# A feed-forward norm whose square sum comes from three sums gathered in the output projection

## The chip, the core and the metric

One core of one Trainium2 chip runs the whole program. The metric is device time in microseconds (us) from launch to end. The engines are TensorE (PE in the profile, PEld for its weight loads), VectorE (DVE), ScalarE (ACT), GpSimd (POOL) and SyncE (SP, which here only issues transfers).

## The reference

The model is two layers of a diffusion backbone over 256 context tokens and 256 latent tokens, 1024 channels wide. What matters here is the end of the token mixer and the start of the feed-forward part of each layer:

```python
def rmsnorm(x, g):
    xf = x.astype(jnp.float32)
    y = xf * lax.rsqrt(jnp.mean(xf * xf, axis=-1, keepdims=True) + NORM_EPS)
    return (y * g.astype(jnp.float32)).astype(x.dtype)
...
        m_l = merge_branches(hl, (ya_l, yb_l, yc_l, yd_l), w_branch[l], w_gate[l], b_gate[l], w_o[l])
        xl = xl + mod_l[2] * rmsnorm(m_l, norm_mix_post[l])
        f_l = conv_ffn(modulate(rmsnorm(xl, norm_ffn_pre[l]), mod_l[3], mod_l[4]), ffn_up[l], ffn_conv[l], ffn_down[l])
```

`merge_branches` ends in a product with `w_o`; `conv_ffn` starts with a product with `ffn_up` (1024 to 5632). The modulation vectors `mod_l` are products of a conditioning vector with `ada_w`. In layer 0 the same is done for the context tokens, with modulation values of their own.

## The kernel before

**Layout.** Activations are kept channels on partitions, tokens on the free side: eight tiles `X[:, i, :]` of 128 channels by 512 tokens (layer 0; 256 in layer 1). Every large product runs in a split form: each fp32 weight block of 128 output channels (a half of a 1 MB `ring` slot of 256 columns) is split by ScalarE into a rounded high part `whi` (L931) and by VectorE into the rest `wlo` (L1366), and the activation likewise. `project` (L1929 to L1931) then makes one output tile of 128 x 512 with 8 x 3 matmuls: high x high, high x low, low x high. `split_until(n)` on either engine splits all halves up to number n; the weights of a tile are split about three tiles ahead (`SPLIT = 3`), in the stream of that engine's other work. SyncE fills the ring of three slots; a slot may be refilled once its two halves are split.

**Order.** There is no scheduler: each engine runs its own hand-ordered list and semaphores join them. PSUM has eight banks, given to the jobs of `job_list` in turn; a job waits until the job eight places before it has freed its bank.

**The stage in question.** In the gate stage four rounds (J = 0 to 3) multiply gates with the branch products (DVE L1818, L1821), and split the sum into `AR` (ACT L1295, DVE L1826). Then come the eight tiles of `w_o`. For each, ScalarE squares the PSUM tile into `SQB` (L904) and copies it to `OB` (L1303); VectorE adds up the squares (L1834). After the last tile:

1. `sum_squares(l, 1)`: TensorE multiplies the squares with a 128 x 128 matrix of ones (L1910), which sums over channels. An fp32 matmul is two instructions in the trace.
2. `norm_root`: ScalarE takes Ln (L910) and Exp (L913), which gives 1/rms in `rs`.
3. `residual`: VectorE scales all eight tiles of `OB` by `rs` (L1426) and adds them, times the gain `amod`, to `X` (L1432, two halves of 256 tokens, as latent and context tokens have different gains). ScalarE squares each new `X` tile (L904), TensorE sums them (L1910).
4. `norm_root` again (L910, L913), then `norm_apply` and `norm_finish`: VectorE multiplies `X` by the new root (L1418), ScalarE applies scale and shift in two halves (L960) and rounds to the high part `H2` (L966), VectorE makes the low part (L1405).
5. `project_first` (L1952 to L1954) runs the first three tiles of `ffn_up` abreast: for each of the first five `H2` tiles it runs all three output tiles, so that it can start when `H2` tile 0 is there; then it finishes each output tile with the `H2` tiles 5 to 7. The other 41 tiles of `ffn_up` go through `project`.

While the two norms run, TensorE is given four modulation blocks of the next layer as filler (`fill(("gap", l, 1))` and `(("gap", l, 2))`): `mod` products (L1976) whose rows ScalarE copies (L944) and `modt` transposes (L1984) that VectorE reads (L1377). Their 1 MB weights go through two buffers `gapbuf` (SP L674); the second pair is loaded when the first is used.

After each `ffn_up` tile ScalarE evacuates it (L1329), VectorE runs two convolution steps (L1863, L1865), ScalarE a Silu (L1334), GpSimd a product (L887).

The lines that keep the split ahead in this stage are, on ScalarE and VectorE (before):

```python
                    split_until(min(half_no(("wo", l, j)) + 1 + SPLIT, half_no(("up", l, 0, 0)) + SPLIT))
...
                        split_until(min(half_no(("up", l, j, g)) + 1 + SPLIT, half_no(("down", l, 0)) + SPLIT))
```

so at the end of the projection exactly the first three halves of `ffn_up` are split.

## Time and profile before

| | us |
|---|---|
| median of 3 runs | 1695.55 (1695.1 to 1696.14) |
| the profiled execution, its own time | 1692.54 |
| its span, first to last instruction | 1690.6 |
| TensorE busy | 1601.5 (95%) |
| VectorE busy | 894.9 (53%) |
| ScalarE busy | 773.6 (46%) |
| GpSimd busy | 302.9 (18%) |
| mean granted TensorE clock, share of full | 0.982 |

The span is 1.94 us less than the execution's own time, which holds what lies around it. The profiled execution is 3.0 us faster than the median of the three timed runs. The busy share of TensorE counts matmuls from start to modelled end, and says where the engine had none, not how fast it ran.

### The profile page before, as it was taken

What the parts mean: (1) busy time and instruction counts of PE and PEld (TensorE: products, weight loads), DVE (VectorE), ACT (ScalarE), POOL (GpSimd) and SP (SyncE); (2) the same over time, 40 slices, a digit from 0 to 9 for tenths busy, and PEclk for the clock granted to TensorE, in tenths of its full rate; (3) what the DMA queues carried; (4) which work ended last, traced back from release to release, by engine and by line L of the source; (5) the groups of instructions that cost most, each with busy time, mean ns of one, the idle gap of its engine ahead of it and who ended that gap; (6) DMA issues with size and microseconds to landing.
All of it is one profiled execution on the core that took longest, in us unless ns stands there. A gap on an engine that the chain in (4) does not pass through costs nothing.

```text
span 1690.6 us, 33036 instructions
## 1 busy us (share of the span) xinstructions
PE 1601.5 (95%) x14136; PEld 1312.3 (78%) x14136; DVE 894.9 (53%) x1438; ACT 773.6 (46%) x1279; POOL 302.9 (18%) x241
## 2 busy tenths in 40 slices
PE   6999999998899998999999998999988899999997
PEld 3788777777766675888888885987876789889997
DVE  3264455564344435555554225655676355667754
ACT  4332456473333235443443224524666444566652
POOL 0150235322100000122222000221442120012201
PEclk9999999998999999999999999999999999999999
DMA  9743234233852133233324434833423384544553
GB/s 336 185 158 100 96 107 154 73 131 103 276 194 87 63 125 100 75 100 100 100 88 84 114 107 150 254 124 107 132 68 127 77 286 165 198 166 166 181 172 116
DMA packets 230496, 234.41 MB, mean 139 GB/s; under 512 B 5904, under 2 KB 217232, under 8 KB 230352
## 3 DMA queue, kind: packets, MB, share of 16 engines
q1 hardware_dynamic: 210720, 190.09, 34.6%
q0 software_dynamic: 15024, 35.92, 7.8%
q10 hardware_dynamic: 4608, 6.29, 1.1%
q8 instruction: 113, 1.85, 0.4%
q14 instruction: 31, 0.25, 0.1%
HBM read 216.55 MB, written 15.73 MB: 137 GB/s over the span
## 4 chain that ended last, share of the span: by engine, by line
PE 70%; DVE 5%; issue 3%; ACT 2%; DMA 0%; POOL 0%; ACTq 0%; DVEq 0%; POOLq 0%
PE ps L1929 17%; PE ps L1930 17%; PE ps L1931 17%; PE ps L2319 5%; PE ps L2176 1%; PE ps L2164 1%; PE ps L1976 1%; PE ps L2216 1%; DVE X L1432 1%; DVE wlo L1366 1%; PE ps L1952 1%; PE ps L2138 1%; PE ps L1953 1%; PE ps L2127 1%; PE ps L1954 1%
## 5 line engine op out<-in xcount | busy, mean ns | idle before, releaser
L931 ACT ACTIVATE whi<-ring 128x1024 fp32r<-128x1024 f32 (+1 forms) x264 | 275.4, 1046 | 556.7 <-PE ps L1931 512.2
L1366 DVE TENSOR_TENSOR wlo<-ring,whi 128x1024 fp32r<-128x1024 f32 (+1 forms) x264 | 327.8, 1246 | 212.0 <-ACT whi L931 211.4
L1929 PE MATMUL ps<-H,whi 128*128 128x512 f32 (+1 forms) x656 | 220.6, 336 | 2.4 <-DVE wlo L1366 2.4
L1931 PE MATMUL ps<-H,wlo 128*128 128x512 f32 (+1 forms) x656 | 220.4, 336 | 0.0
L1930 PE MATMUL ps<-H,whi 128*128 128x512 f32 (+1 forms) x656 | 220.4, 336 | 0.0
L1929 PE MATMUL ps<-HR,whi 128*128 128x512 f32 (+1 forms) x568 | 203.1, 358 | 3.4 <-DVE wlo L1366 3.4
L1931 PE MATMUL ps<-HR,wlo 128*128 128x512 f32 (+1 forms) x568 | 199.0, 350 | 0.0
L1930 PE MATMUL ps<-HR,whi 128*128 128x512 f32 (+1 forms) x568 | 198.9, 350 | 0.0
L1929 PEld LDWEIGHTS ps<-H,whi 128*128 128x128 f32 x656 | 124.5, 190 | 15.7 <-issue 2.9
L1931 PEld LDWEIGHTS ps<-H,wlo 128*128 128x128 f32 x656 | 124.5, 190 | 12.9
L1930 PEld LDWEIGHTS ps<-H,whi 128*128 128x128 f32 x656 | 124.5, 190 | 12.6
L1929 PEld LDWEIGHTS ps<-HR,whi 128*128 128x128 f32 x568 | 108.1, 190 | 20.7 <-issue 7.1
L1930 PEld LDWEIGHTS ps<-HR,whi 128*128 128x128 f32 x568 | 108.3, 191 | 14.2 <-issue 1.0
L1931 PEld LDWEIGHTS ps<-HR,wlo 128*128 128x128 f32 x568 | 108.2, 191 | 14.1
L831 POOL TENSOR_SCALAR pr<-pr,stat 128x512 f32<-128x512 f32 (+1 forms) x48 | 72.2, 1516 | 237.3 <-DVE stat L1638 237.3
L1929 PE MATMUL ps<-UA,whi 128*128 128x512 f32 (+1 forms) x320 | 107.6, 336 | 0.0
L1931 PE MATMUL ps<-UA,wlo 128*128 128x512 f32 (+1 forms) x320 | 107.5, 336 | 0.0
L1930 PE MATMUL ps<-UA,whi 128*128 128x512 f32 (+1 forms) x320 | 107.5, 336 | 0.0
L887 POOL TENSOR_TENSOR CU<-CU,rs 128x512 f32<-128x512 f32 (+1 forms) x22 | 39.5, 1798 | 374.0 <-ACT rs L1334 374.0
L1929 PE MATMUL ps<-HG,whi 128*128 128x512 f32 (+1 forms) x256 | 92.3, 360 | 5.1 <-DVE YB L1776 5.1
L1930 PE MATMUL ps<-HG,whi 128*128 128x512 f32 (+1 forms) x256 | 87.8, 343 | 0.0
L1931 PE MATMUL ps<-HG,wlo 128*128 128x512 f32 (+1 forms) x256 | 87.7, 343 | 0.0
(319 smaller groups left out, 3010.9 us busy)
## 6 DMA issues: line engine op xcount, KB each, us to landing
ring<-in_ffn_up SPq DMA_DIRECT2D x44, 1024.0 KB, 5.0
ring<-in_w_gate SPq DMA_DIRECT2D x32, 1024.0 KB, 5.8
ring<-in_ada_w SPq DMA_DIRECT2D x32, 1024.0 KB, 5.2
ring<-in_w_in SPq DMA_DIRECT2D x24, 1024.0 KB, 6.7
ring<-in_ffn_down SPq DMA_DIRECT2D x32, 512.0 KB, 3.7
ada<-in_ada_w SPq DMA_DIRECT2D x8, 1024.0 KB, 11.6
WB<-in_w_branch POOLq DMA_DIRECT2D x8, 1024.0 KB, 7.7
ring<-in_w_o SPq DMA_DIRECT2D x8, 1024.0 KB, 5.1
```

What stands on the lines that cost most here:

```text
L831: pool.tensor_scalar(pr[:, u % 4, 0:nk], pr[:, u % 4, 0:nk], stat[:, 2, u % 4:u % 4 + 1], None, ALU.mult).then_inc(p_ready, 1)
L887: pool.tensor_tensor(u, u, (rs, rt)[j % 2][:, c0:c1], ALU.mult).then_inc(u_ready, 1)
L931: act.activation(whi[half_slot(m)][:, 0:kn, :], ring[:, SLOT[raw] % RING, 0:kn, P * half:P * half + P], ACT.Copy).then_inc(hi_done, 1)
L1366: dve.tensor_tensor(wlo[half_slot(m)][:, 0:kn, :], ring[:, SLOT[raw] % RING, 0:kn, P * half:P * half + P], whi[half_slot(m)][:, 0:kn, :].b ...
L1432: ins = dve.scalar_tensor_tensor(x, O[:, i - 1, 256 * s:256 * s + 256], amod[:, k, i - 1, s:s + 1], x, ALU.mult, ALU.add)
L1929: pe.matmul(o[:, c0:c1], hi[:, i, :], part(0, k), start=(k == 0), stop=False)
L1930: pe.matmul(o[:, c0:c1], hi[:, i, :], part(1, k), start=False, stop=False)
L1931: last = pe.matmul(o[:, c0:c1], lo[:, i, :], part(0, k), start=False, stop=(k == kn - 1))
L1952: pe.matmul(o, hi[:, k, :], part(0, k)[:, c0:c1], start=(k == 0), stop=False)
L1953: pe.matmul(o, hi[:, k, :], part(1, k)[:, c0:c1], start=False, stop=False)
L1954: last = pe.matmul(o, lo[:, k, :], part(0, k)[:, c0:c1], start=False, stop=(k == KT - 1))
L2319: last = pe.matmul(o[:, c0:c1], wb[:, 2 * i + k, P * (j % 2):P * (j % 2) + P], YB[:, 2 * i + k, c0:c1], start=(k == 0), stop=(k == 1))
```

## The change

Only layer 0 is changed (`FUSED = (0,)`). With O the projected tile times the modulation gain, and r1 the root of the first norm, the new x is x + r1 O, so the sum of its squares over channels is S(x^2) + 2 r1 S(x O) + r1^2 S(O^2). The three sums are gathered before r1 is known:

- In the rounds J = 2 and 3 of the gate stage ScalarE squares the eight `X` tiles and VectorE adds them up in `XX`.
- In the projection ScalarE makes, for each tile, the square of the raw tile, the tile times its gain (two halves) and the square of that; VectorE makes x O and adds all three up.
- TensorE sums over channels with seven ones products (`("sum", l, q)`, four PSUM banks) instead of two for the first norm and eight for the second. VectorE puts the three sums together with five operations of 128 x 512, between the two roots.
- Residual, norm and split of a tile then run tile by tile on VectorE (`scaled_out`, `new_x`, `normed`, `low`); the residual is one addition of 512 columns, as the gain is in O already.
- All four modulation blocks have a buffer of their own and are loaded together at the start of the projection; their jobs stand after the sums, in one row.
- `project_first` takes five tiles of `ffn_up` instead of three. Six halves are split ahead: five in the projection (three in new places of memory), the sixth after the norm. The hidden tiles are stored rotated by six places, off the new places.

```diff
+FUSED = (0,)
+FUSED_WIDTH = 5
...
+GAP_SLOT = [g % (4 if g // 4 in FUSED else 2) for g in range(len(MOD_GAP))]
+GAP_TURN = [GAP_SLOT[:g].count(k) for g, k in enumerate(GAP_SLOT)]
...
+        if l in FUSED:
+            jobs += [("sum", l, q) for q in range(4)] + FILL.get(("gap", l, 1), []) + FILL.get(("gap", l, 2), [])
+        else:
+            jobs += [("ss", l, 1)] + FILL.get(("gap", l, 1), [])
+            jobs += [("ss", l, 2)] + FILL.get(("gap", l, 2), [])
...
+def half_plan():
+
+    extra = {}
+    for l in FUSED:
+        u = HALF[blocks_of(("up", l, 0, 0))[0]]
+        extra.update({u + n: FIRST + n for n in range(SPLIT)})
+    slots, olds, owner, turn = [], [], {}, 0
+    for m in range(len(HALVES)):
+        if m < FIRST:
+            k = m
+        elif m in extra:
+            k = extra[m]
+        else:
+            k, turn = turn % SPLIT, turn + 1
+        slots.append(k)
+        olds.append(owner.get(k))
+        owner[k] = m
+    return slots, olds
+
+
+HALF_SLOT, HALF_OLD = half_plan()
 
 
 def half_no(job):
 
     return HALF[blocks_of(job)[0]]
+
+
+def fused_split(l, j):
+
+    ahead = half_no(("wo", l, j)) + 1 + SPLIT
+    return ahead if j < 4 else half_no(("up", l, 0, 0)) + 2 * (j - 4) + 1
+
+
+def up_split(l, n):
+
+    u = half_no(("up", l, 0, 0))
+    ahead = u + n + 1 + SPLIT
+    if l in FUSED:
+        ahead = max(ahead, u + FUSED_WIDTH + 1)
+    return min(ahead, half_no(("down", l, 0)) + SPLIT)
...
-        whi_at = [132, 136, 140, 112, 116, 120]
-        wlo_at = [144, 148, 152, 156, 160, 164]
-        whi = [at(f"whi{n}", whi_at[n], [KT, P], F32R) for n in range(FIRST)]
-        wlo = [at(f"wlo{n}", wlo_at[n], [KT, P], F32R) for n in range(FIRST)]
+        whi_at = [132, 136, 140, 112, 116, 120, 16, 20, 24]
+        wlo_at = [144, 148, 152, 156, 160, 164, 156, 160, 164]
+        whi = [at(f"whi{n}", whi_at[n], [KT, P], F32R) for n in range(FIRST + SPLIT)]
+        wlo = [at(f"wlo{n}", wlo_at[n], [KT, P], F32R) for n in range(FIRST + SPLIT)]
+        XX = at("XX", 168, [2, T])
         ada = at("ada", 48, [FIRST_SLOTS, KT, SLOT_N])
-        gapbuf = at("gapbuf", 32, [2, KT, SLOT_N])
+        gapbuf = [at(f"gapbuf{n}", (32, 40, 112, 120)[n], [KT, SLOT_N]) for n in range(4)]
...
-            return UA[:, part, j, :] if j < 20 else UB[:, part, j - 20, :]
+            return UA[:, part, (j + 6) % 20, :] if j < 20 else UB[:, part, j - 20, :]
...
+        def tile_of_sums(j):
+
+            return 2 + 2 * ((j - 1) % 2) if j else 0
...
                 if name == ("up", l, 0, 0):
                     sp.wait_ge(acc_lo, 8 * l + 8)
-                    ada_gap(4 * l)
-                    ada_gap(4 * l + 1)
-                if name == ("up", l, 1, 0):
+                    for g in range(4 * l, 4 * l + (4 if l in FUSED else 2)):
+                        ada_gap(g)
+                if name == ("up", l, 1, 0) and l not in FUSED:
...
-                    if m >= FIRST:
-
-                        old = HALVES[half_before(m)][0]
+                    if HALF_SLOT[m] >= FIRST:
+                        act.wait_ge(mm_done, done_at(("br", raw[1], KT - 1, GATE_ORDER[3])))
...
+                        if l in FUSED and J >= 2:
+                            n = 4 * (J - 2) + GATE_ORDER.index(i)
+                            if n == 0:
+                                act.wait_ge(x_back, 16 * (l + 1))
+                            if n > 1:
+                                act.wait_ge(x2_added, 7 * FUSED.index(l) + n - 1)
+                            act.activation(XX[:, min(n, 1), c0:c1], X[:, n, c0:c1], ACT.Square).then_inc(x2_ready, 1)
...
+                first_up = half_no(("up", l, 0, 0))
+                if l in FUSED:
+                    f = FUSED.index(l)
+                    act.preload_act_table_set(ROOT_TABLE)
+                    act.wait_ge(gains_ready, 4 * l + 1)
+                    for j in range(KT):
+                        s = filled(act, ("wo", l, j))
+                        t = tile_of_sums(j)
+                        if j > 2:
+                            act.wait_ge(sums_added, 6 * f + j - 2)
+                        act.activation(SQB[:, t, c0:c1], s[:, c0:c1], ACT.Square).then_inc(s1_ready, 1)
+                        for x in streams(l):
+                            ins = act.activation(OB[:, j, 256 * x:256 * x + 256], s[:, 256 * x:256 * x + 256], ACT.Copy,
+                                                 scale=amod[:, 1, j, x:x + 1])
+                        ins.then_inc(frees(("wo", l, j)), 1)
+                        emptied(act, ("wo", l, j))
+                        act.activation(SQB[:, t + 1, c0:c1], OB[:, j, c0:c1], ACT.Square).then_inc(s3_ready, 1)
+                        if j < KT - 1:
+                            split_until(fused_split(l, j))
+                    s = filled(act, ("sum", l, 1))
+                    act.activation(rt[:, c0:c1], s[:, c0:c1], ACT.Ln, bias=eps[:, 0:1], scale=1.0 / DM)\
+                       .then_inc(frees(("sum", l, 1)), 1)
+                    emptied(act, ("sum", l, 1))
+                    act.activation(rs[:, c0:c1], rt[:, c0:c1], ACT.Exp, scale=-0.5).then_inc(root_ready, 1)
+                    fill(("gap", l, 1))
+                    act.wait_ge(total_ready, f + 1)
+                    link(act.activation(rt[:, c0:c1], SQB[:, 4, c0:c1], ACT.Ln, bias=eps[:, 0:1], scale=1.0 / DM))
+                    act.activation(SQB[:, 5, c0:c1], rt[:, c0:c1], ACT.Exp, scale=-0.5).then_inc(root_ready, 1)
+                    fill(("gap", l, 2))
+                    no = 2 * l + 1
+                    act.wait_ge(gains_ready, 4 * l + 2)
+                    for i in range(KT):
+                        act.wait_ge(h_half, 8 * no + i + 1)
+                        for x in streams(l):
+                            v = OB[:, i, 256 * x:256 * x + 256]
+                            ins = act.activation(v, v, ACT.Identity, bias=mod[:, l, 24 + i, x:x + 1],
+                                                 scale=amod[:, 2, i, x:x + 1])
+                        ins.then_inc(h_full, 1)
+                        act.wait_ge(h_full, 8 * no + i + 1)
+                        act.activation(H2[:, 0, i, c0:c1], OB[:, i, c0:c1], ACT.Copy).then_inc(h_hi, 1)
+                    split_until(first_up + FUSED_WIDTH + 1)
...
+                        if l in FUSED and J >= 2:
+                            n = 4 * (J - 2) + GATE_ORDER.index(i)
+                            dve.wait_ge(x2_ready, 8 * FUSED.index(l) + n + 1)
+                            if n:
+                                if n > 1:
+                                    dve.wait_ge(x2_added, 7 * FUSED.index(l) + n - 1)
+                                dve.tensor_tensor(XX[:, 0, c0:c1], XX[:, 0, c0:c1], XX[:, 1, c0:c1], ALU.add).then_inc(x2_added, 1)
...
+                first_up = half_no(("up", l, 0, 0))
+                if l in FUSED:
+                    f = FUSED.index(l)
+                    gains(l, (1,))
+                    dve.wait_ge(x_back, 16 * (l + 1))
+                    for j in range(KT):
+                        t = tile_of_sums(j)
+                        emptied(dve, ("wo", l, j))
+                        p2 = SQB[:, 7 if j else 6, c0:c1]
+                        if j > 1:
+                            dve.wait_ge(sums_added, 6 * f + j - 1)
+                        dve.tensor_tensor(p2, X[:, j, c0:c1], OB[:, j, c0:c1], ALU.mult).then_inc(p2_ready, 1)
+                        if 0 < j < KT - 1:
+                            dve.wait_ge(p2_ready, 8 * f + j + 1)
+                            dve.tensor_tensor(SQB[:, 6, c0:c1], SQB[:, 6, c0:c1], p2, ALU.add)
+                            dve.wait_ge(s3_ready, 8 * f + j + 1)
+                            dve.tensor_tensor(SQB[:, 0:2, c0:c1], SQB[:, 0:2, c0:c1], SQB[:, t:t + 2, c0:c1], ALU.add)\
+                               .then_inc(sums_added, 1)
+                        if j < KT - 1:
+                            split_until(fused_split(l, j))
+                    r1, r2, w = rs[:, c0:c1], SQB[:, 5, c0:c1], SQB[:, 4, c0:c1]
+                    part = lambda q: filled(dve, ("sum", l, q))[:, c0:c1]
+                    dve.wait_ge(root_ready, norm_no(l, 1) + 1)
+                    dve.tensor_tensor(w, part(2), r1, ALU.mult).then_inc(frees(("sum", l, 2)), 1)
+                    emptied(dve, ("sum", l, 2))
+                    dve.scalar_tensor_tensor(w, part(3), 2.0, w, ALU.mult, ALU.add).then_inc(frees(("sum", l, 3)), 1)
+                    emptied(dve, ("sum", l, 3))
+                    link(dve.tensor_tensor(w, w, r1, ALU.mult))
+                    dve.tensor_tensor(w, w, part(0), ALU.add).then_inc(frees(("sum", l, 0)), 1)
+                    emptied(dve, ("sum", l, 0))
+                    dve.tensor_scalar(w, w, 0.0, None, ALU.max).then_inc(total_ready, 1)
+
+                    no = 2 * l + 1
+
+                    def scaled_out(i):
+                        o = OB[:, i, c0:c1]
+                        dve.tensor_tensor(o, o, r1, ALU.mult).then_inc(scaled, 1)
+
+                    def new_x(i):
+                        x = X[:, i, c0:c1]
+                        dve.wait_ge(scaled, 16 * l + i + 1)
+                        dve.tensor_tensor(x, x, OB[:, i, c0:c1], ALU.add).then_inc(x_ready, 1)
+
+                    def normed(i):
+                        dve.wait_ge(x_ready, 16 * l + i + 1)
+                        dve.tensor_tensor(OB[:, i, c0:c1], X[:, i, c0:c1], r2, ALU.mult).then_inc(h_half, 1)
+
+                    def low(i):
+                        dve.wait_ge(h_hi, 8 * no + i + 1)
+                        dve.tensor_tensor(H2[:, 1, i, c0:c1], OB[:, i, c0:c1], H2[:, 0, i, c0:c1].bitcast(F32),
+                                          ALU.subtract).then_inc(h_ready, 1)
+
+                    scaled_out(0)
+                    fill(("gap", l, 1))
+                    gains(l, (2,))
+                    scaled_out(1)
+                    new_x(0)
+                    dve.wait_ge(root_ready, norm_no(l, 2) + 1)
+                    for i in range(KT):
+                        normed(i)
+                        if i:
+                            low(i - 1)
+                        else:
+                            fill(("gap", l, 2))
+                        if i + 1 < KT:
+                            new_x(i + 1)
+                        if i + 2 < KT:
+                            scaled_out(i + 2)
+                    low(KT - 1)
+                    gains(l, (3,))
+                    split_until(first_up + FUSED_WIDTH + 1)
...
+                if l in FUSED:
+                    f = FUSED.index(l)
+                    outs = [job(("sum", l, q), q)[:, c0:c1] for q in range(4)]
+                    pe.wait_ge(x2_added, 7 * (f + 1))
+                    done(pe.matmul(outs[0], K("ones"), XX[:, 0, c0:c1], start=True, stop=True))
+                    pe.wait_ge(sums_added, 6 * (f + 1))
+                    for q, t in ((1, 0), (2, 1), (3, 6)):
+                        pe.matmul(outs[q], K("ones"), SQB[:, t, c0:c1], start=True, stop=False)
+                    last = tile_of_sums(KT - 1)
+                    for q, t, made in ((1, last, s1_ready), (2, last + 1, s3_ready), (3, 7, p2_ready)):
+                        pe.wait_ge(made, 8 * (f + 1))
+                        done(pe.matmul(outs[q], K("ones"), SQB[:, t, c0:c1], start=False, stop=True))
+                else:
+                    sum_squares(l, 1, SQB)
                 fill(("gap", l, 1))
-                sum_squares(l, 2, SQB)
+                if l not in FUSED:
+                    sum_squares(l, 2, SQB)
                 fill(("gap", l, 2))
 
                 ups = [("up", l, j, g) for j in range(FT) for g in range(2)]
-                project_first(ups[:SPLIT], lambda x, k: H2[:, x, k, :], [(c0, c1)] * SPLIT, (h_ready, 16 * l + 8))
-                for name in ups[SPLIT:]:
+                wide = FUSED_WIDTH if l in FUSED else SPLIT
+                project_first(ups[:wide], lambda x, k: H2[:, x, k, :], [(c0, c1)] * wide, (h_ready, 16 * l + 8))
```

## Rows read from the trace of the kernel before

**Rows 1.** The page, its first line.

```profile
span 1690.6 us, 33036 instructions
```

**Rows 2.** Busy time by stretch: window; us, busy us (instructions), granted clock, DMA share, GB/s.

```profile
602.30:646.40 44.10, 44.10 (x195) 36.38 (x194) 17.43 (x20) 16.78 (x24) 0.00 (x0) 1.00 0.36 119
646.40:669.30 22.90, 17.43 (x101) 7.29 (x99) 15.46 (x34) 14.22 (x26) 0.00 (x0) 0.93 0.56 184
669.30:687.40 18.10, 18.05 (x72) 14.61 (x72) 9.93 (x18) 12.12 (x23) 0.00 (x0) 0.91 0.00 1
```

**Rows 3.** Timeline of PE from the projection's end: start, us, instruction [idle before].

```profile
646.25 1.97 PE L1910 MATMUL ps<-SQB,con 128*128 128x512 f32 x4
648.16 1.07 PE L1976 MATMUL ps<-gapbuf,cpad 128*32 128x256 f32 x16
649.16 0.61 PE L1984 MATMUL ps<-con,mrow 128*128 128x2 f32 x4
...
665.48 0.61 PE L1984 MATMUL ps<-con,mrow 128*128 128x2 f32 x4
669.35 0.68 PE L1952 MATMUL ps<-H,whi 128*128 128x512 f32 x1 [3.26 <-DVE H L1405]
...
687.15 0.39 PE L1954 MATMUL ps<-H,wlo 128*128 128x512 f32 x1
688.13 0.47 PE L1929 MATMUL ps<-H,whi 128*128 128x512 f32 x1 [0.59 <-DVE wlo L1366]
```

**Rows 4.** Timeline of VectorE over the same stretch.

```profile
605.07 1.47 DVE L1826 TENSOR_TENSOR AR<-ACC,AR 128x512 fp32r<-128x512 f32 x2
...
649.86 1.29 DVE L1426 TENSOR_TENSOR OB<-OB,rs 128x512 f32<-128x512 f32 x2
...
661.02 0.22 DVE L1377 TENSOR_TENSOR mod<-ps,vec 128x4 f32<-128x4 f32 x2
664.53 1.89 DVE L1418 TENSOR_TENSOR YB<-X,rs 128x512 f32<-128x512 f32 x3 [3.21 <-ACT rs L913]
668.51 0.69 DVE L1405 TENSOR_TENSOR H<-YB,H 128x512 fp32r<-128x512 f32 x1 [2.09 <-ACT H L966]
...
685.32 0.75 DVE L1863 SCALAR_TENSOR_TENSOR CU<-ps,vec,CU 128x510 f32<-128x510 f32 x1 [6.26 <-ACT CU L1329]
...
686.77 1.22 DVE L1366 TENSOR_TENSOR wlo<-ring,whi 128x1024 fp32r<-128x1024 f32 x1
```

**Rows 5.** Timeline of ScalarE, from round J = 3 of the gate stage on.

```profile
594.13 1.06 ACT L931 ACTIVATE whi<-ring 128x1024 fp32r<-128x1024 f32 x1 [11.67 <-PE ps L1931]
...
646.45 0.60 ACT L904 ACTIVATE SQB<-ps 128x512 f32<-128x512 f32 x1 [3.33 <-PE ps L1931]
...
648.37 0.69 ACT L910 ACTIVATE rt<-ps,eps 128x512 f32<-128x512 f32 x1
649.09 0.63 ACT L913 ACTIVATE rs<-rt 128x512 f32<-128x512 f32 x1
649.63 0.37 ACT L944 ACTIVATE mrow<-ps 128x256 f32<-128x256 f32 x1
...
668.38 1.08 ACT L960 ACTIVATE YB<-YB,mod,amod 128x256 f32<-128x256 f32 x2
```

**Rows 6.** The chain that ended last, at the last branch products: start, us, what.

```profile
599.88 3.00 PE ps L2319 x7
```

**Rows 7.** Groups of one shape over the whole trace: count, busy us, mean ns, idle before.

```profile
L1329 ACT ACTIVATE CU<-ps,vec 128x256 f32<-128x256 f32 x22 | 10.1, 457 | 0.0
L1538 DVE TENSOR_SCALAR sg<-sg 128x512 f32<-128x512 f32 x8 | 3.4, 424 | 0.0
```

**Rows 8.** Busy time by stretch at the two dips of the clock.

```profile
652.00:656.00 4.00, 3.25 (x4) 1.46 (x5) 4.00 (x9) 1.87 (x3) 0.00 (x0) 0.57 1.06 345
669.00:673.00 4.00, 3.65 (x9) 2.94 (x10) 3.39 (x6) 4.00 (x9) 0.00 (x0) 0.57 0.00 0
```

**Rows 9.** SyncE's timeline, and transfers from 600 to 665 us with median time to landing.

```profile
606.57 0.99 SPq L674 DMA_DIRECT2D gapbuf<-in_ada_w  x2
610.80 11.25 SPq L718 DMA_DIRECT2D ring<-in_ffn_up  x2
...
gapbuf<-in_ada_w SPq DMA_DIRECT2D x4, 1024.0 KB, 6.6
```

113 lines of the change are left out of this document (61 added, 52 removed).

## The prediction

> **What bounds the kernel now.** I read the page first: the span [rows 1] is almost filled by TensorE, so time can be won only where TensorE runs out of work, or runs slowly. The busy times by stretch show where that is near the change [rows 2]. In the projection TensorE is busy all 44.10 us, with 195 matmuls: 0.226 us each, so 24 matmuls, one tile, take 5.44 us. The next 22.90 us, from the projection's end to the first `ffn_up` matmul, are the two norms. TensorE looks 76% busy there, but only with ones products and the filler. The timeline gives the ends: ones products start at 646.25, the first `ffn_up` matmul at 669.35 [rows 3]. The third stretch holds the three tiles run abreast: 72 matmuls in 18.1 us where 0.226 each would be 16.3. Then comes a last hole: the third tile's last matmul starts at 687.15, the next one at 688.13 instead of 687.38, and what it waits for is VectorE's split of the fourth half [rows 3]. After that TensorE runs without a hole.
>
> In the norms the chain is VectorE's: after the first root it scales and adds eight tiles from 649.86 to about 661.0, then waits 3.21 us for the second root until 664.53, then 2.09 us more for ScalarE until `H2` tile 0 is split at 668.51 + 0.69 [rows 4]. Everything after 669.35 is a dense row of matmuls, so whatever brings that point forward moves the end as much, and the hole behind the three tiles adds to it.
>
> **The change, part by part.** I build the new timeline on the same clock, with 646.25 as the end of the projection.
>
> *Gate stage.* Eight squares on ScalarE and seven additions on VectorE. Price if nothing hid them: an addition goes every 0.60 us (starts of 1.29 for two, less the overlap [rows 4]), 4.2 us in all; a square 0.63 at most [rows 5], 5.0 in all. TensorE is full in this stage and ScalarE has idle times up to 11.67 us [rows 5], so they lie under it. The tightest place is the end: the addition after round 3 puts the two `AR` low parts, 605.07 for 1.47, back by 0.6, to 607.1. The last of them is wanted by the 22nd matmul of the projection, at about 602.7 + 21 x 0.226 = 607.5. Cost 0, with 0.4 us to spare; without that cover 0.6 at most.
>
> *Projection.* Per tile ScalarE now has a square 0.60, two scaled half copies of 0.46 (the nearest row is the scaled evacuation of 256 columns, 457 ns [rows 7]), a square 0.63 and from the fifth tile on two splits of 1.06: 4.3 us or less in 5.44. VectorE has a product and an addition of 0.69, a double addition of 1.22 (as wide as a split [rows 4]) and two splits of 1.22: 5.0 us, counted without overlap, in 5.44. It is hidden. VectorE now waits for tile j before it splits ahead, but the halves are still three tiles, some 16 us, ahead.
>
> *Transfers.* All four modulation blocks now stand ahead of the `ffn_up` loads in SP's queue: 4 MB instead of 2 from 606.6 on. One lands in 6.6 us, and the first ring load was issued only at 610.80 [rows 9]. In the stretch at 652 to 656, with the queue full, 345 GB/s are moved [rows 8], so 1 MB needs 3.0 us and four need 12: done by 620, the first ring load by 623. It is needed at the fifth tile, about 630. The tightest load is that of the third ring block: its slot comes free with the split of the last `w_o` half, now in the fifth tile's work at 635.5; with 6.6 us it lands at 642.1, and ScalarE wants it at 644.1. Cost 0.
>
> *Sums.* TensorE has seven ones products, 14 instructions. A stream of fp32 matmuls without waits takes 3.00 / 7 = 0.43 each [rows 6]; four with waits took 1.91, 0.48 each (646.25 to 648.16 [rows 3]). I take 0.43, as only the last three products could wait, and their inputs are there by 648.6 (646.45 + 0.60 + 2 x 0.46 + 0.63 [rows 5, 7]). So the x^2 sum and the three opening products end at 649.7, the O-square sum closes at 650.5, the others at 651.4 and 652.3; by 0.48 the first would be 0.5 us later. The first norm alone took two products, so this step costs 2.3 us against before.
>
> *First root.* Hand-over 0.15, Ln 0.69, Exp 0.63 [rows 5], 0.14 to VectorE: 652.2 (before 649.86).
>
> *Combination.* Four VectorE operations one after the other at 0.69 + 0.04 and a maximum with zero. The last is not in the trace as such; its nearest row is a tensor_scalar of 128 x 512 at 0.42 [rows 7], the upper end a tensor_tensor's 0.69. With 0.42: 655.5. Second Ln and Exp: 0.1 + 0.69 + 0.63 + 0.03 + 0.14, so the second root is there at 657.1.
>
> *VectorE's queue.* While ScalarE makes it, VectorE does `scaled_out(0)`, two filler reads, a gain, `scaled_out(1)` and `new_x(0)`: three at 0.60, the rest 0.5, from 655.5 to 657.9. So the queue and not the root sets the start of the first `normed`: 0.8 us which the order costs. It ends at 658.6.
>
> *Tile 0.* ScalarE: 0.05, scale and shift 1.08, rounding 0.63 with 0.03 ahead: 660.4. VectorE meanwhile: filler reads 0.3, `new_x(1)`, `scaled_out(2)`, `normed(1)`: 660.7. Then `low(0)`, 0.69, and 0.15 to TensorE: 661.6. The filler must be out of the way: its third block waits for the bank that the combination frees at 655.1, then 1.07, 0.54, 1.07, 0.54 in a row [rows 3] end at 658.4, just before VectorE asks (658.6). I add 0.1 for that meeting: TensorE starts at 661.7 instead of 669.35. **Gain 7.6 us.** Where it comes from: of the eleven microseconds of VectorE in `residual` and the three of waiting behind them, the first `H2` tile now needs only its own part.
>
> *Feeding the products.* A tile costs VectorE four operations of 0.60, 2.4 us, while five products abreast use one `H2` tile in 15 x 0.226 = 3.4. TensorE isn't starved once it has begun. With three abreast it would be (2.0 us).
>
> *The hole at 687.38.* The sixth half is split right after the norm, near 678, and wanted at 690. The seventh is the next that could be late: its place comes free with the fourth tile, about 661.7 + 1.7 + 111 x 0.226 = 688.5, ScalarE then needs 1.06, VectorE first finishes convolution and low part of earlier tiles (to about 692.7) and needs 1.22: 693.9, wanted at 661.7 + 1.7 + 144 x 0.226 = 695.9. **Gain 0.75 us**, margin 2.
>
> *Clock.* In the stretches at 652 to 656 and 669 to 673 the granted clock was 0.57, that is 1.2 GHz for most of them [rows 8], both after a stretch in which TensorE had little or nothing (3.26 us idle before the second [rows 3]). The second costs: nine matmuls took 3.7 us instead of 2.0, 1.7 us, which is in the before time. After the change TensorE idles from 658.4 to 661.7, again 3.3 us, so I leave the same 1.7 in, a difference of 0.
>
> The Trainium skill, "TensorE: Matmul & The Clock Gate", section "Part 1: The HAM clock gate", says that half rate is the default and that activity releases it, so that a pause brings it back. By that rule the trace agrees (0.57 right behind the 3.26 us pause), and the sum with it is the sum without it as long as the pause is as long as before.
>
> **Sum.** 7.6 + 0.75 = 8.4 us (rounded up from 8.35). The profiled execution was 1692.54 with a span of 1690.6, so it would be 1684.1; on the median of the timed runs 1695.55 - 8.4 = **1687.1 us**, minus 0.5%. Three microseconds between profile and median are the measure of how far one run may be off; 0.2% (3.4 us) is what I call no change.
>
> **The rivals.**
> 1. *The clock.* If it falls sooner, so that ones products or filler run at 1.2 GHz, or stays down twice as long, the price is another 1.7 to 3.5 us: 1688.8 to 1690.6. For it: the first dip came behind the same filler. Against: now it follows six dense microseconds. If it doesn't fall at all, the 1.7 comes back: 1685.4. The skill's rule on the clock gate, named above, allows all three, since it ties the clock to what TensorE did before.
> 2. *The next split is late.* If the five evacuations abreast hold VectorE up by more than the 2 us of margin, the hole returns behind tile five with up to 2.4 us more (two splits): 1687.9 to 1689.5.
> 3. *The gate stage isn't free.* The squares wait for additions in VectorE's order and the other way round. If all 9.2 us came to light the gain would be gone: 1696.3, no change. Against it: ScalarE's idle times.
> 4. *The transfers, the other side.* ScalarE stands at the split of the fifth `ffn_up` half until the third ring block lands, and the last projection tile stands behind it. Each microsecond beyond 2 us of margin moves all that follows. To be slower than before by over 0.2% it would have to land 2 + 8.4 + 3.4 = 13.8 us late, in 20 us instead of 6.6: 1699 and more. For it: twice the loads at once; against: 15 us lie between them.
>
> **How the numbers follow.** Forecast 0.68; clock worse 0.12, clock not falling 0.07; late split 0.06; gate stage 0.04; transfers 0.03. The forecast's own bounds come from the sums (+0.5), the maximum (+0.3), the meeting of filler and VectorE (+0.5) and, downwards, overlaps that I didn't take (-1). The range reaches over both clock cases: 1684.3 to 1690.6. Faster by over 0.2% means below 1692.2: 0.93; same 0.04; slower 0.03.
>
> **What would show it.** In the profile after, from the projection's end: seven ones products in 6 us; the first `ffn_up` matmul 15.4 us later instead of 23.1; 120 matmuls in five tiles abreast without a wait for `low`; no wait for `wlo` behind them; TensorE as full as before in the gate stage and the projection. I'd be wrong if the combination's five operations took much over 3.3 us, if VectorE reached `normed(0)` later than 2.4 us after them, or if the clock fell elsewhere.

## The result and the profile after

| | before | after |
|---|---|---|
| median of 4 runs, us | 1695.85 (1695.1 to 1699.49) | 1686.07 (1685.43 to 1687.27) |
| ratio, 95% interval | | 0.9941 (0.9921 to 0.9961) |
| profiled execution, us | 1692.54 | 1686.38 |

The change makes the kernel faster by 0.6%, some 10 us with an interval of 6.6 to 13.4. The prediction was 1687.1 us, 8.4 less than the 1695.55 us from which it starts, the median of the first three runs before; a fourth, of 1699.49 us, gives the 1695.85 of the table. The changed kernel was timed twice more in the experiments, beside runs of the kernel before on the same chips: 0.9944 (0.9917 to 0.9972) and 0.9965 (0.994 to 0.9989). The mean of the three ratios is 0.9950, 8.5 us of 1696.

The first line of the page after, to be read beside [rows 1]:

```profile
span 1684.6 us, 33075 instructions
```

The span fell by 6.0 us only. The busy times by stretch show what the stage itself gained: window, then busy us (instructions) of PE, PEld, DVE, ACT and POOL, granted clock, DMA share, GB/s.

```profile
604.14:648.24 44.10, 44.10 (x195) 36.38 (x194) 32.20 (x38) 25.78 (x41) 0.00 (x0) 1.00 0.65 214
648.09:663.16 15.07, 12.32 (x95) 6.25 (x94) 10.42 (x21) 8.48 (x17) 0.00 (x0) 1.00 0.21 71
663.16:692.11 28.95, 28.95 (x121) 23.77 (x121) 20.37 (x33) 17.97 (x29) 1.30 (x1) 0.94 0.00 1
664.00:668.00 4.00, 4.00 (x12) 3.17 (x11) 4.00 (x8) 2.66 (x6) 0.00 (x0) 0.57 0.00 0
0.00:50.00 50.00, 35.12 (x187) 21.83 (x188) 17.09 (x32) 25.48 (x43) 0.19 (x4) 0.86 1.01 341
333.00:337.00 4.00, 4.00 (x41) 2.34 (x39) 1.37 (x2) 1.19 (x2) 0.00 (x0) 0.57 0.00 0
```

And the last two of these stretches in the kernel before:

```profile
0.00:50.00 50.00, 33.88 (x186) 20.79 (x187) 16.75 (x32) 25.48 (x43) 0.19 (x4) 0.93 1.01 341
333.00:337.00 4.00, 3.85 (x107) 2.64 (x105) 2.36 (x5) 2.19 (x4) 0.00 (x0) 1.00 0.02 4
```

The projection ends at 648.09 in this execution, 1.84 us later than in [rows 3]. The same matmuls followed through both traces say where the difference comes from. It is not the first 50 us, although the granted clock was 0.86 there instead of 0.93: the matmul that starts at 50.83 in the execution before starts at 50.57 in this one, and it is still 0.26 us early near 301. At 333 to 337, long before the changed stage, the clock was 0.57 against 1.00, with 41 matmuls for 107, and near 347 the execution is 1.45 us late. A second dip near 405 (0.66 in 404 to 409, against 1.00) brings that to 3.7, and the execution before has its own at 413 to 424 (0.53); from 460 on the difference is 1.84. So I count from the end of the projection on. The first window is that of [rows 2], moved by 1.84: TensorE has its 195 matmuls in 44.10 us as before, with 32.20 us of VectorE's work beneath it instead of 17.43 and 25.78 of ScalarE's instead of 16.78. The second is the norms, 15.07 us where they were 23.10. The third is five `ffn_up` tiles' worth of matmuls, 28.95 us where the kernel before needs 29.76 (669.35 to 699.11). Together the stage went from 52.86 to 44.02, a gain of 8.8 us against the 8.4 of the sum. Behind it, from the fifth tile's end to the end of the span, the execution before took 991.5 us and that after 992.5; over all fourteen profiles of this text it is 990.5 to 996.7 for the same work, with the lower granted clock in 33 to 46 us of it. That scatter is why one span is a poor scale here.

PE's timeline after: start, us, instruction [idle before <- what ended it].

```profile
648.09 1.02 PE L2526 MATMUL ps<-XX,con 128*128 128x512 f32 x2
648.95 2.74 PE L2529 MATMUL ps<-SQB,con 128*128 128x512 f32 x6
651.53 2.74 PE L2533 MATMUL ps<-SQB,con 128*128 128x512 f32 x6
654.19 1.07 PE L2161 MATMUL ps<-gapbuf,cpad 128*32 128x256 f32 x16
...
663.16 0.47 PE L2137 MATMUL ps<-H,whi 128*128 128x512 f32 x1 [2.75 <-DVE H L1998]
...
692.11 0.39 PE L2114 MATMUL ps<-H,whi 128*128 128x512 f32 x1
```

The seven sums run in a row without a wait, 6.10 us up to the filler. The pause is 2.75 us where [rows 3] had 3.26, and ends with VectorE's low part of `H2` tile 0. Behind the five tiles abreast (692.11) there is no idle time; [rows 3] had 0.59 there.

VectorE's timeline after:

```profile
653.97 0.69 DVE L1972 TENSOR_TENSOR SQB<-ps,rs 128x512 f32<-128x512 f32 x1 [3.62 <-ACT rs L1384]
...
656.86 0.43 DVE L1979 TENSOR_SCALAR SQB<-SQB 128x512 f32<-128x512 f32 x1
657.21 0.68 DVE L1985 TENSOR_TENSOR OB<-OB,rs 128x512 f32<-128x512 f32 x1
...
659.55 0.69 DVE L1994 TENSOR_TENSOR OB<-X,SQB 128x512 f32<-128x512 f32 x1
...
662.33 0.68 DVE L1998 TENSOR_TENSOR H<-OB,H 128x512 fp32r<-128x512 f32 x1
...
664.74 0.68 DVE L1998 TENSOR_TENSOR H<-OB,H 128x512 fp32r<-128x512 f32 x1
...
694.07 1.22 DVE L1472 TENSOR_TENSOR wlo<-ring,whi 128x1024 fp32r<-128x1024 f32 x1
```

L1972 to L1979 are the combination; L1985 is `scaled_out`, L1994 `normed`, L1998 `low`. In [rows 4] VectorE scaled and added eight tiles from 649.86 to 661, and tile 0 was normed at 664.53. Now tile 0 is normed 11.46 us after the projection, and a tile follows every 2.41 us (662.33, 664.74).

ScalarE's timeline after, the second root:

```profile
656.87 0.38 ACT L1001 ACTIVATE mrow<-ps 128x256 f32<-128x256 f32 x1 [1.15 <-PE ps L2161]
657.33 0.72 ACT L1387 ACTIVATE rt<-SQB,eps 128x512 f32<-128x512 f32 x1
658.08 0.63 ACT L1388 ACTIVATE SQB<-rt 128x512 f32<-128x512 f32 x1
...
660.33 1.09 ACT L1396 ACTIVATE OB<-OB,mod,amod 128x256 f32<-128x256 f32 x2
```

A row copy of the filler stands ahead of the second Ln in ScalarE's order. Here it costs nothing; two of the experiments below turn on it.

### The profile page after: what moved, and what is told of

The parts are those of the page before. It is cut to its first block, busy times and chain, and to the rows that moved or that the text cites. A ratio compares the mean times of both kernels' runs of the same rounds, so it can differ in the third digit from the quotient of the medians.

```text
span 1684.6 us, 33075 instructions
## 1 busy us (share of the span) xinstructions
PE 1601.4 (95%) x14130; PEld 1316.4 (78%) x14130; DVE 912.0 (54%) x1456; ACT 782.2 (46%) x1295; POOL 302.9 (18%) x241
## 4 chain that ended last, share of the span: by engine, by line
PE 72%; DVE 4%; issue 2%; ACT 2%; DMA 1%; POOL 0%; ACTq 0%; DVEq 0%; POOLq 0%
PE ps L2114 17%; PE ps L2116 16%; PE ps L2115 16%; PE ps L2504 5%; PE ps L2361 2%; PE ps L2349 1%; PE ps L2161 1%; PE ps L2401 1%; PE ps L2137 1%; PE ps L2139 1%; PE ps L2138 1%; PE ps L2323 1%; PE ps L2312 1%; DVE wlo L1472 1%; DVE X L1538 1%
## 5 line engine op out<-in xcount | busy, mean ns | idle before, releaser
L2114 PE MATMUL ps<-H,whi 128*128 128x256 f32 (+1 forms) x640 | 214.3, 335 | 1.8 <-DVE wlo L1472 1.8
L2115 PE MATMUL ps<-H,whi 128*128 128x256 f32 (+1 forms) x640 | 214.2, 335 | 0.0
L2116 PE MATMUL ps<-H,wlo 128*128 128x256 f32 (+1 forms) x640 | 214.2, 335 | 0.0
L2114 PEld LDWEIGHTS ps<-H,whi 128*128 128x128 f32 x640 | 121.5, 190 | 14.0 <-issue 1.9
L2115 PEld LDWEIGHTS ps<-H,whi 128*128 128x128 f32 x640 | 121.5, 190 | 12.2
```

Of the source, the lines that this page charges most:

```text
L2114: pe.matmul(o[:, c0:c1], hi[:, i, :], part(0, k), start=(k == 0), stop=False)
L2115: pe.matmul(o[:, c0:c1], hi[:, i, :], part(1, k), start=False, stop=False)
L2116: last = pe.matmul(o[:, c0:c1], lo[:, i, :], part(0, k), start=False, stop=(k == kn - 1))
```

## The experiments

The measures are **A**, from the first ones product to the first `ffn_up` matmul, and **B**, from there to the end of 120 matmuls (27.3 us at full clock without a wait). Both come from the profile of each kernel, and A repeats to 0.01 us. B holds the dip of the clock. Where ratios stand, they are against the kernel before on the same chip.

| kernel | A | B | A + B | median us (runs) | ratio (95%) |
|---|---|---|---|---|---|
| before | 23.10 | 29.76 | 52.86 | | |
| after | 15.07 | 28.95 | 44.02 | 1686.07 (4) | 0.9941 (0.9921 to 0.9961) |
| again | 15.07 | 28.78 | 43.85 | 1685.6 (10) | 0.9944 (0.9917 to 0.9972) |
| staged | 22.50 | 28.67 | 51.17 | 1694.5 (10) | 1.0002 (0.9974 to 1.003) |
| wide_only | 22.98 | 30.01 | 52.99 | 1693.32 (10) | 0.998 (0.9954 to 1.0005) |
| three_abreast | 15.07 | 31.58 | 46.65 | 1687.3 (10) | 0.9961 (0.9936 to 0.9986) |
| root_sum_first | 15.16 | 29.67 | 44.83 | 1691.58 (1) | |
| short_queue | 14.28 | 30.18 | 44.46 | 1690.31 (1) | |
| kept_warm | 15.07 | 27.29 | 42.36 | 1684.13 (10) | 0.9941 (0.992 to 0.9963) |
| short_chain | 14.19 | 27.32 | 41.51 | 1681.89 (7) | 0.9928 (0.99 to 0.9957) |
| copies_later | 13.31 | 27.30 | 40.61 | 1688.46 (12) | 0.9931 (0.9904 to 0.9958) |
| changed_beside | 15.07 | 28.90 | 43.97 | 1689.32 (12) | 0.9965 (0.994 to 0.9989) |
| copies_beside | 13.30 | 27.29 | 40.59 | 1684.22 (9) | 0.9922 (0.9894 to 0.995) |
| no_x2 | 15.08 | 28.91 | 43.99 | 1686.82 (1) | |

**The changed kernel once more**, unaltered.

> The changed kernel once more, to see what belongs to the change and what to one execution. In its first profile the projection ended 1.8 us later than before although nothing ahead of it gained work; I hold that for clock dips in the first 50 us. If so, the distance from the projection's end to the first ffn_up matmul is 15.1 us again (within 0.1), while the projection's end itself may move by some microseconds. The rival, that the squares and additions in the gate stage cost 1.8 us, wants that end at 648 again. Time 1686 us.

A is the same to the hundredth, B to 0.2 us. The projection ended at 647.13, another place again, so the rival, which wanted 648, is out. What the expectation says of the first 50 us is not borne out, as shown above.

**Staged: the three sums stay, residual and norm run one after the other.**

```diff
-                    scaled_out(1)
-                    new_x(0)
+                    for i in range(KT):
+                        if i + 1 < KT:
+                            scaled_out(i + 1)
+                        new_x(i)
                     dve.wait_ge(root_ready, norm_no(l, 2) + 1)
...
-                        if i + 1 < KT:
-                            new_x(i + 1)
-                        if i + 2 < KT:
-                            scaled_out(i + 2)
```

> The three sums are kept, but residual and norm go in stages again: all eight tiles are scaled and added, then all are normed. Theory (the gain is that the first tile needs only its own part of VectorE's work): seven more pairs of 0.60 us stand ahead of the first normed tile, so the first ffn_up matmul comes about 8 us later, some 23 us after the projection's end, as in the kernel before; only the hole behind the abreast tiles stays closed. Time about 1694. Rival (the gain is the eight squares and ones products and the wait for the second root that are gone): the first matmul comes at most 3 us later, time 1689.

PE's timeline:

```profile
679.39 0.77 PE L2135 MATMUL ps<-H,whi 128*128 128x512 f32 x1 [10.18 <-DVE H L1998]
```

TensorE idles 10.18 us instead of 2.75 and A is 22.50: of the 8.0 us by which A got shorter, 7.4 are the order of the tiles, and the ratio is back at 1.0002. The sums alone buy 0.6 us; what they are worth is that they allow the order.

**Wide only: five tiles abreast and the loads and splits for them, with the two norms as before.**

```diff
-FUSED = (0,)
+FUSED = ()
+WIDE = (0,)
...
-                wide = FUSED_WIDTH if l in FUSED else SPLIT
+                wide = FUSED_WIDTH if l in WIDE else SPLIT
```

> The norms of the kernel before (sums after the residual, in stages), with only the other part of the change: five tiles abreast, six halves split ahead, four filler buffers. Theory: the distance from the projection's end to the first ffn_up matmul is 23.1 us as before, and only the hole behind the abreast tiles goes, 0.75 us: time about 1695. Rival (the width matters for more, as five abreast also cover the slow arrival of the H2 tiles, 1.5 us apart before): more than 1.5 us gained.

A stays (22.98), and the hole behind the abreast tiles is gone. But in this execution the clock stayed down longer, as the busy times by stretch show:

```profile
670.00:674.00 4.00, 3.63 (x9) 2.90 (x10) 3.41 (x6) 4.00 (x9) 0.00 (x0) 0.50 0.00 0
674.00:678.00 4.00, 4.00 (x15) 3.17 (x14) 3.28 (x5) 4.00 (x10) 0.00 (x0) 0.74 0.00 0
```

24 matmuls in 8 us where 35 fit: B is 2.7 us over 27.3, against 1.7 for the dip in the kernel before, and so eats the 0.75 of the hole. The expected gain of 0.75 is thus in the hole, but not in A + B, and the timed ratio can't tell this from no change.

**Three abreast: the change with the width of before.**

```diff
-FUSED_WIDTH = 5
+FUSED_WIDTH = 3
```

> Everything of the change, but three tiles abreast instead of five; five halves are still split in the projection. Theory: the H2 tiles arrive every 2.4 us, three abreast use one in 9 x 0.227 = 2.0, so TensorE waits 0.4 us at each of the tiles 1 to 4 once the clock is up: at most 1.5 us slower than the changed kernel, less where the slow clock covers it. No hole behind the third tile, as the fourth and fifth half are there. Rival: the five are what closes the hole; then 0.75 us and more come back behind the third tile.

PE's timeline:

```profile
676.48 0.50 PE L2137 MATMUL ps<-H,whi 128*128 128x512 f32 x1 [0.97 <-DVE H L1998]
...
678.39 0.50 PE L2137 MATMUL ps<-H,whi 128*128 128x512 f32 x1 [0.95 <-DVE H L1998]
```

The width is worth 2.6 us (46.65 against 44.02), more than the 1.5 that I had expected at most; the median is 1.7 us above that of again, on the same chip. From one start to the next, each of the two waits costs 1.1 us. There is no idle time behind the third tile, so what closes the hole is that more halves are split ahead, not the width. I had the place of the waits wrong too: TensorE does not wait at `H2` tiles 1 to 4, where the slowed clock and VectorE's lead cover for it, but at tiles 6 and 7, which the kernel's order comes to only once three tiles have used up the first five.

**The x^2 sum last**, so that the first root's sum is closed by the second of the seven products and not by the fifth. The four sums' banks are reordered with it.

```diff
-                    for q, t in ((1, 0), (2, 1), (3, 6)):
-                        pe.matmul(outs[q], K("ones"), SQB[:, t, c0:c1], start=True, stop=False)
...
-                    for q, t, made in ((1, last, s1_ready), (2, last + 1, s3_ready), (3, 7, p2_ready)):
+                    for q, t0, t, made in ((1, 0, last, s1_ready), (2, 1, last + 1, s3_ready), (3, 6, 7, p2_ready)):
+                        pe.matmul(outs[q], K("ones"), SQB[:, t0, c0:c1], start=True, stop=False)
...
+                    pe.wait_ge(x2_added, 7 * (f + 1))
+                    done(pe.matmul(outs[0], K("ones"), XX[:, 0, c0:c1], start=True, stop=True))
```

> The changed kernel with the seven ones products in another order: the sum that the first root needs is opened and closed first, the x^2 sum comes last. Theory (behind the projection a chain of TensorE, ScalarE, VectorE is what counts, and the first root waits for five products of which it needs two): the first Ln starts about 2.5 us earlier; the combination then waits for its second sum, which closes after six products, 5.2 us; so the first ffn_up matmul comes 13.6 us after the projection's end instead of 15.1. Rival (the filler, which follows the sums in TensorE's order and ends 12.2 us after the projection's end in any case, becomes the bound): it comes no more than 1 us earlier.

A miss: A is 15.16 instead of 13.6. VectorE's timeline of it, then ScalarE's:

```profile
655.92 0.43 DVE L1979 TENSOR_SCALAR SQB<-SQB 128x512 f32<-128x512 f32 x1
...
657.61 0.16 DVE L1483 TENSOR_TENSOR mod<-ps,vec 128x4 f32<-128x4 f32 x1 [0.59 <-PE ps L2169]
```

```profile
657.10 0.38 ACT L1001 ACTIVATE mrow<-ps 128x256 f32<-128x256 f32 x1 [1.15 <-PE ps L2161]
657.38 0.71 ACT L1387 ACTIVATE rt<-SQB,eps 128x512 f32<-128x512 f32 x1
```

The combination is done at 656.35, 8.12 us after the first ones product instead of 9.20: 1.1 us earlier and not 2.5, since its second operation now waits 1.03 us for TensorE's next sum. But the second Ln starts at 657.38: ahead of it stands the row copy, which waits for TensorE's filler. VectorE's two filler reads wait for TensorE as well. The 1.1 us won in the chain was lost to two orders that had been written for the old chain.

**Short queue: VectorE does only `scaled_out(0)` and `new_x(0)` ahead of `normed(0)`**; the filler reads and tile 1 come later. Not shown in the cut: the gain is made before the projection, and ScalarE's last row copy follows the first `H2` tile.

```diff
                     scaled_out(0)
-                    fill(("gap", l, 1))
-                    gains(l, (2,))
-                    scaled_out(1)
                     new_x(0)
                     dve.wait_ge(root_ready, norm_no(l, 2) + 1)
-                    for i in range(KT):
+                    normed(0)
+                    fill(("gap", l, 1))
+                    scaled_out(1)
+                    new_x(1)
+                    normed(1)
+                    low(0)
```

> The changed kernel with VectorE's and ScalarE's small jobs moved: the gain vector of the norm is made before the projection, the filler reads follow the first normed tile and the first low part, ScalarE's last row copy follows the first H2 tile, and one tile less is scaled ahead of the root. Theory (VectorE reaches the first normed tile 0.7 us after the second root is there): that 0.7 us is gained and the first matmul comes 14.3 us after the projection's end. Rival (the second low part, behind ScalarE's scale and rounding, sets the start in any order): 15.1 as before.

ScalarE's timeline, the second root's Exp, then VectorE's, `normed(0)`:

```profile
661.17 0.63 ACT L1389 ACTIVATE SQB<-rt 128x512 f32<-128x512 f32 x1
```

```profile
661.83 0.69 DVE L1998 TENSOR_TENSOR OB<-X,SQB 128x512 f32<-128x512 f32 x1
```

A is 14.28, as expected. The second root is done 10.62 us after the first ones product (651.18) as in the changed kernel, and `normed(0)` starts at 10.65 instead of 11.46: the 0.8 us that I had put down to VectorE's queue is there. ScalarE's copy had to move with it: in the changed kernel it starts 11.85 us after the first ones product, behind a wait for TensorE's filler, and here the first scale and shift starts at 11.44. B is 30.18 in this one execution, since the clock fell for longer.

**Kept warm: three more ones products behind the filler**, into a bank that `ffn_up` overwrites. They are work that nobody uses.

```diff
+                if l in FUSED:
+                    for n in range(3):
+                        pe.matmul(bank(("up", l, 0, 0))[:, c0:c1], K("ones"), XX[:, 0, c0:c1], start=True, stop=True)
```

> The changed kernel with three ones products thrown away (their result is written into the bank of the first ffn_up tile and overwritten) in the 2.75 us in which TensorE waits for the first H2 tile. Theory (the dip of the clock behind that pause costs 1.6 us, as eight matmuls take 0.43 instead of 0.23, and comes from TensorE having had little to do): the dip goes and the 120 abreast matmuls take 27.3 instead of 28.9 us; the first one comes as early as before. Rival (the dip has another cause, or its length depends on the phase only): it stays at 28.8 or is paid elsewhere.

Busy time behind the norms:

```profile
672.00:676.00 4.00, 3.93 (x18) 3.30 (x18) 4.00 (x7) 2.84 (x5) 0.00 (x0) 1.00 0.00 0
```

18 matmuls in 4 us where the changed kernel had 12, clock 1.00 where it had 0.57; A is untouched, B is 27.29. The dip is the pause's doing, and costs 1.5 to 1.7 us. The timed runs don't resolve that gain: their ratio is 0.9941, where the three of the changed kernel are 0.9941 to 0.9965.

**Short chain: the x^2 sum last and the short queue together.** The edits are the two above.

> root_sum_first and short_queue in one kernel. Theory: the two add up until the filler bounds; TensorE's filler ends 12.3 us after the projection's end, so the first ffn_up matmul comes 13.0 to 13.3 us after it, 1.8 to 2.1 us earlier than in the changed kernel, and as TensorE then pauses for 1 us only, the clock doesn't fall and gives another 1.6 us. Time about 1682.5. Rival: the clock falls all the same, 1684.

```profile
658.50:662.50 4.00, 3.94 (x17) 3.30 (x18) 3.90 (x7) 2.81 (x5) 0.00 (x0) 1.00 0.00 0
```

The clock stays up behind a pause of 1.77 us, as expected, and B is 27.32. A is 14.19 and not 13.0 to 13.3, for the reason found in root_sum_first: the second Ln stood behind the row copy, and started a microsecond after the combination was done.

**Copies later: short chain, with the second row copy moved behind the second root in ScalarE's order.**

```diff
-                    fill(("gap", l, 1))
+                    fill(("gap", l, 1), 0)
                     act.wait_ge(total_ready, f + 1)
...
-                    fill(("gap", l, 2))
+                    fill(("gap", l, 1), 1)
+                    fill(("gap", l, 2), 0)
```

> short_chain with one more job moved: ScalarE's second row copy of the filler, which stands ahead of the second Ln in its order and waits for TensorE's filler, now follows the second root. In short_chain and in root_sum_first that Ln began 0.28 us after the copy and 1 us after the combination was done. Theory (this copy took back what the earlier first root gave): the second Ln begins about 0.1 us after the combination, the second root comes 1 us earlier, and the first ffn_up matmul comes 13.2 to 13.6 us after the projection's end instead of 14.2. Rival (the rest of the filler, ending 12.3 us after the projection's end, or the third copy ahead of the first scale and shift, takes it back): 14.0 or more.

VectorE's timeline, then ScalarE's:

```profile
665.71 0.43 DVE L1984 TENSOR_SCALAR SQB<-SQB 128x512 f32<-128x512 f32 x1
```

```profile
666.17 0.72 ACT L1388 ACTIVATE rt<-SQB,eps 128x512 f32<-128x512 f32 x1 [0.44 <-DVE SQB L1984]
```

The Ln now starts 0.03 us after the maximum has ended, and waits for nothing else. A is 13.31, inside the expectation.

**The changed kernel and copies later side by side**, on one chip.

> The changed kernel unaltered, on one chip with the next kernel, so that the two can be compared through the same runs of the kernel before. Expected: ones to first ffn_up product 15.07, clock dip of 1.6 behind it, ratio 0.993 to 0.995.

> The version with the x^2 sum last, VectorE's short queue and ScalarE's row copies moved, once more. Its stage measured 13.31 + 27.30 = 40.6 from the ones products to the end of five tiles, the changed kernel's 44.0. Theory: its median lies 3.4 us below the changed kernel's (2.0 to 4.5). Rival: part of it is given back later, where single executions scatter by more than that: under 1.5.

PE's timeline of copies_beside:

```profile
662.30 0.47 PE L2144 MATMUL ps<-H,whi 128*128 128x512 f32 x1 [0.89 <-DVE H L2003]
```

The pause is down to 0.89 us and the stage takes 40.59 us against 43.97, 3.4 less. The medians are 5.1 us apart, above the 2.0 to 4.5 expected; the means of the two sets of runs, 1690.6 and 1683.3, are 7.3 apart with a standard error of 1.7, so that on this chip the times alone show that the second kernel is faster. By how much they say less well: over all chips the mean ratios are 0.9927 (copies_later, copies_beside) and 0.9950 (after, again, changed_beside), some 4 us apart, and the changed kernel's 0.9965 lies outside the 0.993 to 0.995 expected. The size is read from the stage in the profile. Against the kernel before, this version is faster by 0.7 to 0.8%.

**No x^2 in the gate stage.** This kernel leaves out seven of the eight squares and all seven additions; the square sum of the input is then that of tile 0 alone.

```diff
-                            act.activation(XX[:, min(n, 1), c0:c1], X[:, n, c0:c1], ACT.Square).then_inc(x2_ready, 1)
+                                act.activation(XX[:, 0, c0:c1], X[:, 0, c0:c1], ACT.Square).then_inc(x2_ready, 1)
...
-                                dve.tensor_tensor(XX[:, 0, c0:c1], XX[:, 0, c0:c1], XX[:, 1, c0:c1], ALU.add).then_inc(x2_added, 1)
```

> Leaves out seven of the eight x^2 squares and all seven additions of the gate stage, so the square sum of the input is that of one tile and the output is wrong by it. Theory: they lie hidden, so the distance from the first branch product to the ones products stays 178.2, to within 0.1, and the first ffn_up product comes 15.07 after the ones. Rival: they delay the AR splits, and the distance shrinks by 0.2 to 0.6.

A landmark ahead of the gate stage is a product with `YB` in the mixer. PE's timeline of the kernel before, of the changed one and of this one:

```profile
466.35 1.88 PE L2310 MATMUL ps<-YB,con 128*128 128x512 f32 x4
```

```profile
468.19 1.88 PE L2495 MATMUL ps<-YB,con 128*128 128x512 f32 x4
```

```profile
466.60 1.88 PE L2486 MATMUL ps<-YB,con 128*128 128x512 f32 x4
...
646.50 1.02 PE L2517 MATMUL ps<-XX,con 128*128 128x512 f32 x2
```

The expectation speaks of a landmark a little later; measured from this one, the distance to the ones products is 179.90 us in all three: before (646.25), after (648.09) and without x^2 (646.50). It is 179.90 in the other eleven profiles too. The squares and additions cost nothing, shown by taking them out.

## Why the prediction was right

Counted from the end of the projection, 646.25 there and 648.09 in the profile after:

| step of the prediction | predicted | measured |
|---|---|---|
| first root at VectorE, combination starts | 5.95 | 5.88 |
| the seven sums end | 6.05 | 6.10 |
| combination done | 9.25 | 9.20 |
| second root done on ScalarE | 10.7 | 10.62 |
| `normed(0)` starts | 11.65 | 11.46 |
| filler ends | 12.15 | 12.32 |
| `low(0)` starts | 14.45 | 14.24 |
| first `ffn_up` matmul | 15.4 | 15.07 |
| seventh half split / wanted | 47.65 / 49.65 | 47.20 / 49.46 |

*Gate stage and projection at nothing.* Right. VectorE's timeline in the profile after, the addition and the low parts behind it:

```profile
606.90 0.68 DVE L1936 TENSOR_TENSOR XX<-XX 128x512 f32<-128x512 f32 x1
607.51 1.29 DVE L1939 TENSOR_TENSOR AR<-ACC,AR 128x512 fp32r<-128x512 f32 x2
```

The distance of 179.90 us does not move by 0.01 with the x^2 work or without it. The tightest place was predicted well too: the `AR` low parts start at 607.51, on the clock of before 605.67, where I had 605.07 + 0.6. So rival 3 is refuted.

*Transfers at nothing.* Right as far as the traces go: TensorE has no idle time in the projection. The four blocks took 9.1 us each in the median and not 6.6, and still ScalarE splits the fourth and fifth half right behind the seventh tile's square (644.21 + 0.63):

```profile
644.75 1.99 ACT L988 ACTIVATE whi<-ring 128x1024 fp32r<-128x1024 f32 x2
```

I did not provoke a late ring load, so rival 4's price is untested.

*Sums, combination, maximum.* The 14 instructions took 6.10 us, 0.44 each, and the maximum 0.43 where I had taken 0.42 from the nearest row.

*The start of TensorE.* A gained 8.0 us instead of the predicted 7.6. The 0.4: `normed(0)` and `low(0)` came 0.2 earlier, and the 0.1 that I had added for the meeting of filler and VectorE was not needed; the rest is rounding, since from `low(0)` to the first product it took 0.83 us, as in the sum (0.69 + 0.15). The term was right in mechanism and a twentieth too small. That it comes from the order of the tiles and not from the sums as such is shown by staged; that 0.8 us of what remained lay in VectorE's queue is shown by short_queue.

*The hole.* Right: 0.75 us gone, and the next split was ready 2.3 us ahead, so rival 2 did not come. Three_abreast has no hole either, so it is the halves split ahead that close it. The remark that three abreast would be starved holds, and is worth more than the hole: VectorE makes an `H2` tile in 2.4 us and three products use it in 2.0, 0.4 apiece, and three_abreast needs 2.6 us more in A + B.

*Clock.* Right in its difference, with the pause 2.75 us long instead of 3.3 and the dip 1.6 us dear. That the dip came out alike is in part luck, as the three profiles named below show. Kept_warm and short_chain show that the dip belongs to the pause and that rival 1's good side (1.7 us back) exists. Its bad side exists too: in wide_only, root_sum_first and short_queue B is 2.4 to 2.9 us over 27.3, not 1.6. That is 0.8 to 1.3 us more, less than the 1.7 to 3.5 of the rival. The chance of 0.12 for it was not too large. The Trainium skill, "TensorE: Matmul & The Clock Gate", section "Part 1: The HAM clock gate", has half rate as the default that activity lifts, and around the pause these runs agree (0.57 behind 2.75 us of it, 1.00 with products in it). The last section has a stretch in which the clock stayed at 0.50 although TensorE was busy.

*The time.* The profile says 8.8 us for the stage, the mean of three timings 8.5, the first timing alone 10. The 8.4 of the prediction lies within all their intervals. That the 8.5 meets it to 0.1 us is luck with intervals this wide; the stage is the test, and there the sum was 0.4 too small.

## What to carry to other kernels

A statistic that closes a stage (a norm's square sum) can be put together from sums that are ready earlier. The sums themselves gained 0.6 us here; the 7.4 came from the fact that tile 0 no longer had to wait for tiles 1 to 7. So change the order with it, and give the consumer enough width that it does not outrun the producer.

When a chain gets shorter, the hand-written orders of the other engines become its next waits. Root_sum_first gained nothing until ScalarE's row copy (copies_later) and VectorE's reads (short_queue) had been moved as well; together they gave 1.8 us in A and, with the shorter pause, the clock's 1.6.

Where single executions scatter by more than the change, measure the distance between two landmarks in the profile. Here it repeated to 0.01 us while the medians of the changed kernel lay 3.7 us apart.

## What the runs showed of the hardware

The clock moves more than the change does, in places that no edit touched. The projection's end lay between 644.37 (short_chain) and 658.01 (copies_later) in fourteen profiles, with the 179.90 us ahead of it the same in all of them. The four latest ends, 653.85 to 658.01 (changed_beside, staged, kept_warm, copies_later), share one thing: some 31 us at half rate between 431 and 466, in the mixer, where the other ten profiles have at most 13.7 us in one piece. Matmul for matmul, each of the four falls 10.5 to 10.8 us behind short_chain between its 431 and its 460. Busy time of copies_later, then of short_chain:

```profile
435.00:463.00 28.00, 28.00 (x309) 19.41 (x299) 8.31 (x27) 5.15 (x9) 0.00 (x0) 0.50 0.71 226
```

```profile
435.00:463.00 28.00, 25.20 (x442) 20.28 (x439) 12.97 (x28) 8.01 (x11) 3.92 (x5) 1.00 0.98 340
```

TensorE counts as busy in all 28 us of the first, and the clock stays at 0.50 all the same. Why these four had it and the others not, no run here shows.

The length of the pause alone did not set the dip. Behind 3.26 us (before, wide_only), 10.18 (staged) and 2.75 us of pause it fell in every profile. Six profiles have the 2.75; the cost in B was 1.5 to 1.7 us in four of them (after, again, changed_beside, no_x2) and 2.4 in root_sum_first; three_abreast has waits in it. Behind 1.95 us (short_queue) it fell too and cost 2.9, while behind 1.77 (short_chain) and 0.9 (copies_later, copies_beside) it stayed at full speed. Each of these short pauses is one or two profiles, so they don't say what pause is short enough.

One of the twelve executions of copies_later took 5137 us and is left out of its ratio; without it the median is 1687.63. It did not come back in the nine executions of copies_beside, and I have no explanation.
